# One block for the first load, the first norm and the first projections

**Profile.** The page is one execution under the profiler, slowest core; times in us unless marked ns, Lnnn a source line. Parts: engine busy times, 40 slices in busy tenths (PEclk is TensorE's granted clock), DMA queues, the critical chain, the costliest instruction groups (busy, mean ns, idle before and its releaser), DMA issues. The chain is left out here.

```text
span 2513.8 us, 34646 instructions
## 1 busy us (share of the span) xinstructions
PE 2411.1 (96%) x13815; PEld 2050.2 (82%) x13815; DVE 1750.4 (70%) x2026; ACT 1416.7 (56%) x1624; POOL 136.5 (5%) x176
## 2 busy tenths in 40 slices
PE   6999999999998999998999999999999999999997
PEld 6797789888777898787998888888888888888885
DVE  3357655544676555576545678898899888888987
ACT  4544544453454445433434547777777777777775
POOL 0102200000121000060000000000000000000000
PEclk9999999999999999899999989999999999999998
DMA  8243455533345555405556249999999999999997
GB/s 290 103 140 133 157 188 185 191 135 111 132 151 182 180 198 142 96 1 187 179 188 209 86 134 340 367 366 364 359 363 360 357 354 366 361 356 351 366 362 244
DMA packets 391568, 586.59 MB, mean 233 GB/s; under 512 B 21168, under 2 KB 284656, under 8 KB 391280
## 3 DMA queue, kind: packets, MB, share of 16 engines
q1 hardware_dynamic: 391408, 584.38, 68.7%
HBM read 580.14 MB, written 4.19 MB: 232 GB/s over the span
## 5 line engine op out<-in xcount | busy, mean ns | idle before, releaser
L3408 DVE TENSOR_TENSOR moe_low<-ring,moe_high 128x2048 fp32r<-128x2048 f32 x288 | 658.8, 2290 | 94.2 <-ACT moe_high L3368 90.8
L3368 ACT CAST moe_high<-ring 128x2048 fp32r<-128x2048 f32 x288 | 548.9, 1909 | 143.9 <-PE bank L3312 72.6
L3312 PE MATMUL bank<-moe_high,moe_xh 128*128 128x512 f32 x896 | 243.2, 393 | 1.0 <-PEq L3147 1.0
L3312 PE MATMUL bank<-moe_low,moe_xh 128*128 128x512 f32 x896 | 241.3, 391 | 0.0
L3312 PE MATMUL bank<-moe_high,moe_xl 128*128 128x512 f32 x896 | 240.7, 390 | 0.0
L3312 PEld LDWEIGHTS bank<-moe_high,moe_xh 128*128 128x128 f32 x896 | 168.0, 188 | 38.0 <-issue 1.1
L3312 PEld LDWEIGHTS bank<-moe_high,moe_xl 128*128 128x128 f32 x896 | 168.2, 188 | 37.1
L3312 PEld LDWEIGHTS bank<-moe_low,moe_xh 128*128 128x128 f32 x896 | 168.2, 188 | 37.1
L2079 DVE TENSOR_TENSOR chain_low<-ring,chain_high 128x2048 fp32r<-128x2048 f32 x48 | 110.0, 2292 | 115.7 <-ACT chain_high L2052 115.7
L2052 ACT CAST chain_high<-ring 128x2048 fp32r<-128x2048 f32 x44 | 84.2, 1913 | 139.9 <-PE bank L2023 106.0
L3318 PE MATMUL bank<-moe_high,moe_hh 128*128 128x512 f32 x448 | 128.5, 408 | 0.0
(11 more groups left out here) (518 smaller groups left out, 4860.4 us busy)
## 6 DMA issues: line engine op xcount, KB each, us to landing
ring<-in_moe_w_gate SPq DMA_DIRECT2D x199, 512.0 KB, 5.5
ring<-in_moe_w_up SPq DMA_DIRECT2D x199, 512.0 KB, 7.1
ring<-in_moe_w_down SPq DMA_DIRECT2D x95, 1024.0 KB, 7.5
ring<-in_w_in SPq DMA_DIRECT2D x22, 2048.0 KB, 8.1
ring<-in_w_down SPq DMA_DIRECT2D x14, 2048.0 KB, 7.8
ring<-in_w_up SPq DMA_DIRECT2D x10, 2048.0 KB, 8.1
xT<-in_moe_w_down SPq DMA_DIRECT2D x18, 1024.0 KB, 7.5
xT<-in_moe_w_gate SPq DMA_DIRECT2D x31, 512.0 KB, 5.5
```

The lines of the kernel that those rows point to most:

```text
L3312: mm = pe.matmul(core.banks[i % 2][:], (xl if other_low else xh)[:, place(m), 4 * part + c, :], wt[:, c, :], start=(part == 0 and j == 0 a ...
L3368: act.copy(unit(high, u), ring.raw(u)).then_inc(s["weight_high"], 1)
L3408: dve.tensor_tensor(unit(low, u), ring.raw(u), unit(high, u), ALU.subtract)\
```

**Timings so far.**

- time, median of 3 runs: 2517.83 us (2513.12 to 2519.05)
- span of the profiled execution (no further time is given for it): 2513.8 us
- PE busy over the span: 2411.1 us (96%)
- DVE busy, ACT busy: 1750.4 us (70%), 1416.7 us (56%)
- PE busy in 0 to 11.30 us: 0.00 us
- PE busy in 11.30 to 22.86 us: 3.68 us
- PE busy in 22.86 to 58.90 us: 35.36 us
- granted TensorE clock in each of the three: 1.00
- moved by DMA in each of the three: 302, 332, 261 GB/s
- wait of SP for the constants: 7.9 us

**Computes.**

```python
def _rmsnorm(x, g):
    xf = x.astype(jnp.float32)
    y = xf * lax.rsqrt(jnp.mean(xf * xf, axis=-1, keepdims=True) + NORM_EPS)
    return (y * g.astype(jnp.float32)).astype(x.dtype)
...
# first block, first layer: the normed rows go through w_in,
# whose first 3 x 512 columns are q, k and v of the first attention branch;
# attention, a gated sum of branches, an MLP follow, then a second layer,
# a gated delta net, a SwiGLU, a banded attention and a mixture of 8 experts
```

**Patch.** All of the start becomes one block of two parts. x comes in two transfers, one for each tile of tokens. The 128 columns of the constants that hold the identity come ahead of the rest, the first 256 columns of the first weight tile ahead of its other 256, and the rest of the constants behind the second weight tile. Each engine waits on a semaphore of what it uses. The warming of the square root reads a value that GpSimd writes, VectorE takes three of the four products with the gain (before, GpSimd took three), and row tile 0 goes through the root before ScalarE squares row tile 1. Within the projections TensorE and VectorE wait for the lead units, since no block's end stands between. SyncE waits for the last constants before it issues the third and fourth weight tiles.

```diff
-        self.w.wait(act, self.tile)
+        if self.there is None:
+            self.w.wait(act, self.tile)
+        else:
+            act.wait_ge(self.there, 16)
...
+class Start:
...
+    def load(self, sp):
+        core, s = self.core, self.s
+        for t in range(NT):
+            sp.dma_start(core.x[:, t, :], self.a["x"][0, t * P:(t + 1) * P, :]).then_inc(s[f"x{t}"], 16)
+        core.affine.fetch(sp, "mix0")
+        sp.dma_start(core.const("ident"), self.a["consts"][:, 0:P]).then_inc(s["ident"], 16)
+        chunks, parts = self.w.plan[0]
+        tile, cols = self.w.tile(0, chunks, BW), 2 * P
+        sp.dma_start(tile[:, :, 0:cols], parts[0][:, :, 0:cols]).then_inc(s["first_columns"], 16)
+        sp.dma_start(tile[:, :, cols:BW], parts[0][:, :, cols:BW]).then_inc(self.w.landed[0], 16)
+        self.w.load(sp, 1)
+        sp.dma_start(core.consts[:, P:], self.a["consts"][:, P:]).then_inc(s["consts"], 16)
...
+def first_norm_part(core, start, norm, lead, small_loads):
...
+    def sync_program(sp):
+        start.load(sp)
+        small_loads(sp)
+        norm.fetch(sp)
+        start.wait_consts(sp)
+
+    def pool_program(pool):
+        pool.memset(norm.warm, 1.0).then_inc(s["warm"], 1)
+        core.affine.wait(pool, norm.row)
+        pool.wait_ge(s["x1"], 16)
+        norm.gain(pool, 1, 0).then_inc(norm.s["gained"], 1)
+
+    def pe_program(pe):
+        pe.wait_ge(s["ident"], 16)
+        norm.turn_rows(pe)
+
+    def act_program(act):
+        act.wait_ge(s["warm"], 1)
+        act.activation(norm.warm, norm.warm, ACT.Sqrt)
+        for t in range(NT):
+            act.wait_ge(s[f"x{t}"], 16)
+            for half in range(2):
                 norm.squares(act, t, half, core.banks[4 + 2 * half + t][:])
...
+            norm.root(act, t)
+        act.wait_ge(norm.s["step"], 3)
+        act.mul(norm.dst[:, 0, :], core.flat_xT()[:, 0, :], norm.views["rstd"][:, 0, :]).then_inc(norm.s["normed0"], 1)
+        for u in range(2):
+            lead.high(act, u).then_inc(norm.s["led"], 1)
+
+    def dve_program(dve):
+        dve.wait_ge(s["x0"], 16)
+        core.affine.wait(dve, norm.row)
+        for half in range(2):
+            norm.step(norm.gain(dve, 0, half))
+        norm.first_part(dve, 0)
+        assert norm.invert(dve, 0) == 3
+        norm.first_part(dve, 1)
+        dve.wait_ge(s["x1"], 16)
+        norm.step(norm.gain(dve, 1, 1))
+        dve.wait_ge(norm.s["step"], norm.invert(dve, 1))
+        dve.wait_ge(norm.s["gained"], 1)
+        dve.tensor_scalar(norm.dst[:, 1, :], core.flat_xT()[:, 1, :], norm.views["rstd"][:, 1, :], None, ALU.mult)\
+           .then_inc(norm.s["normed1"], 1)
...
             if m >= lead:
                 pe.wait_ge(s["weight_high"], m - lead + 1)
+            elif joined:
+                x.wait_led(pe, m)
...
-                if m == 0 or units[u][1] == 0:
+                if m == lead or units[u][1] == 0:
                     w.wait(act, jobs[units[u][0]][0])
...
+    if first is None:
+        run(core, part)
+    else:
+        run_all(core, first, part)
...
-            sp.dma_start(core.x[:], a["x"].rearrange("o (t p) d -> p (o t) d", p=P)).then_inc(loaded, 16)
-            core.affine.fetch(sp, "mix0")
-            sp.dma_start(core.consts[:], a["consts"]).then_inc(loaded, 16)
-            w.load(sp, 0)
-            sp.wait_ge(loaded, 16 * 2)
```

More of the change, by code:

```diff
@@ L349, with __init__ @@
 class Lead:
-    def __init__(self, core, w, tile, raw, halves):
-        self.core, self.w, self.tile, self.raw, self.halves = core, w, tile, raw, halves
+    def __init__(self, core, w, tile, raw, halves, there=None):
+        self.core, self.w, self.tile, self.raw, self.halves, self.there = core, w, tile, raw, halves, there
     def high(self, act, u):
-        self.w.wait(act, self.tile)
+        if self.there is None:
+            self.w.wait(act, self.tile)
+        else:
+            act.wait_ge(self.there, 16)
         return act.copy(self.core.unit(self.core.high, u, self.raw(u), self.halves), self.raw(u))
@@ L361, in mlp_lead, with projection_lead @@
     return Lead(core, w, first, lambda u: w.tile(first, KC, BW)[:, :, u * 2 * P:(u + 1) * 2 * P], False)
-def projection_lead(core, w, first):
-    return Lead(core, w, first, lambda u: w.tile(first, KC, BW)[:, :, u * P:(u + 1) * P], True)
+def projection_lead(core, w, first, there=None):
+    return Lead(core, w, first, lambda u: w.tile(first, KC, BW)[:, :, u * P:(u + 1) * P], True, there)
 def idle_products(core, pe, bank, n):
@@ L627, in fetch, with __init__, wait_consts @@
             self.core.affine.fetch(sp, self.following)
[L630 to L647, removed]
-                norm.squares(act, t, half, core.banks[4 + 2 * half + t][:])
[L649 to L661, removed]
+class Start:
+    def __init__(self, core, a, w):
+        self.core, self.a, self.w = core, a, w
+        self.s = {n: core.sem(f"start_{n}") for n in ("x0", "x1", "ident", "consts", "first_columns", "warm")}
+    def load(self, sp):
[10 more added lines that the diff above has]
+        sp.dma_start(core.consts[:, P:], self.a["consts"][:, P:]).then_inc(s["consts"], 16)
+    def wait_consts(self, eng):
+        eng.wait_ge(self.s["consts"], 16)
@@ new lines, in first_norm_part @@
+def first_norm_part(core, start, norm, lead, small_loads):
+    s = start.s
+    def sync_program(sp):
[17 more added lines that the diff above has]
+            for half in range(2):
+                norm.squares(act, t, half, core.banks[4 + 2 * half + t][:])
+            norm.root(act, t)
[17 more added lines that the diff above has]
+           .then_inc(norm.s["normed1"], 1)
+    return Part(sync_program, pool_program, pe_program, act_program, dve_program)
@@ L817, in pair, with split_projection_part @@
     return core.banks[2 * (n % 2)], core.banks[2 * (n % 2) + 1]
-def split_projection_part(core, tag, w, jobs, x=None, first_bank=0, before=None, beside=None, angles=None, side=None):
+def split_projection_part(core, tag, w, jobs, x=None, first_bank=0, before=None, beside=None, angles=None, side=None,
+                          joined=False):
     nc = core.nc
@@ L966, in dve_program @@
                     dve.wait_ge(s["weight_high"], m - lead + 1)
+                elif joined:
+                    x.wait_led(dve, m)
                 dve.tensor_tensor(unit(core.low, u), raw(u), unit(core.high, u), ALU.subtract)\
@@ L977, in split_projection_part, with split_projection_stage @@
     return Part(sync_program, pool_program, pe_program, act_program, dve_program), s
-def split_projection_stage(core, *args, **kinds):
-    part, _ = split_projection_part(core, *args, **kinds)
-    run(core, part)
+def split_projection_stage(core, *args, first=None, **kinds):
+    part, _ = split_projection_part(core, *args, joined=first is not None, **kinds)
+    if first is None:
+        run(core, part)
+    else:
+        run_all(core, first, part)
 def copy(eng, core, out, in_):
@@ L1575, with __init__ @@
 class Angles:
-    def __init__(self, core, positions, cos, sin, tmp):
-        self.core, self.positions, self.cos, self.sin = core, positions, cos, sin
+    def __init__(self, core, start, positions, cos, sin, tmp):
+        self.core, self.start, self.positions, self.cos, self.sin = core, start, positions, cos, sin
         self.s = {n: core.sem(f"angle_{n}") for n in ("loaded", "step", "done")}
@@ L1601, in dve @@
         dve.wait_ge(s["loaded"], 16)
+        self.start.wait_consts(dve)
         then(dve.tensor_copy(posf, pos))
@@ L2197, in layers @@
     with core.semaphores() as of_branches:
+        start = Start(core, a, w)
         for i in range(DEPTH + 1):
@@ L2205, in layers @@
                             following=f"mlp{i}" if i < DEPTH else "ln00", order=Norm.BY_TOKENS)
-                lead = projection_lead(core, w, base) if i < DEPTH else projection_lead(core, gdn, 0)
+                there = None if i else start.s["first_columns"]
+                lead = projection_lead(core, w, base, there) if i < DEPTH else projection_lead(core, gdn, 0)
+                first_part = None
                 if i == 0:
-                    angles = Angles(core, a["positions"], core.cos, core.sin, core.angle_room)
+                    angles = Angles(core, start, a["positions"], core.cos, core.sin, core.angle_room)
                     def small_loads(sp):
-                        w.load(sp, 1)
                         angles.load(sp)
@@ L2215, in small_loads @@
                         core.band.load(sp)
-                    norm_stage(core, norm, lead, small_loads)
+                    first_part = first_norm_part(core, start, norm, lead, small_loads)
                 else:
@@ L2236, in layers @@
                         (base + 2, "N", BW, keep_N(core, v))], norm, 4,
-                        before=None if i else lambda sp: w.fill(sp, 2), angles=None if i else angles)
+                        before=None if i else lambda sp: w.fill(sp, 2), angles=None if i else angles, first=first_part)
```

(1 more changed line is left out.)

**After the run.** Run time stayed within half a per cent, down by 0.39%.

The changed kernel takes 2507.01 us (median of 6 runs, 2503.53 to 2510.60) against 2517.89 us (6 runs, 2513.12 to 2520.42) for the kernel before on the same chip. The ratio is 0.9961 with a 95% interval of 0.9950 to 0.9971, that is 9.8 us less, between 7.3 and 12.6.

What follows compares the result with a forecast made beforehand. The prediction took the gain's landing near 7.5 us to bound the norm, put the turning at 12.4 and the second unit near 19.1 instead of 28.77, and took 9.6 from 2517.8 for 2508.2 us, range 2502.5 to 2514.

Steps and rivals of the forecast that it cites:

- Where the change acts: In the head, where TensorE does almost nothing; from the second unit at 28.77 us it is 96% busy, so savings reach the end.
- The gain as the new bound: At the start of the norm: the gain's transfer, issued at 1.31 us, still lands near 7.5 and holds the norm.
- The norm's chain: From the gain's landing at 7.5 us to the scaling of row tile 0: the turning starts at 12.4 instead of 17.14.
- its terms of 1.34, 0.5, 1.7 and 1.13 us: In the norm: two products with the gain, first root 0.5, ScalarE's two squares and root 1.7, scaling of row tile 0 1.13.
- the two products with the gain on VectorE: In the norm after the gain lands: 0.67 us each, from 7.5 to 8.9.
- The end of the turning and the first unit: After the norm: turning ends at 16.1 us, x_high copies overlap it, first unit takes 2.9 from 16.2, second starts near 19.1.
- The saving of 9.6 us: At the start of the second unit: near 19.1 us against 28.77 before, a saving of 9.6 us.
- The third weight tile: In the later transfers: issued near 23 or 24 us, it should land about 32 and is wanted near 36.
- The way to a slower time that the prediction named: Behind the head: the longer row of transfers starves the projections or the queue, about 2522 us; chance of slower 0.04.

**Why the prediction was right.**

**Main cause of the outcome.** The kernel got 9.8 us faster because TensorE's dense work starts 9.0 us earlier: its second unit of weights runs from 19.80 us instead of 28.77, and afterwards it is as busy as before. With every wait and the new order of transfers but a block's end left between the norm and the projections, the kernel took 2518.02 us against 2519.03 for the kernel before, ratio 1.0002, with the second unit at 29.13: the norm was done 4 us earlier, and all engines then stood at the block's end until SyncE had issued its last small transfer at 22.9. With that block's end kept and only the small transfers issued behind it, the kernel took 2509.40 us and the second unit was at 22.13. So most of the gain is that nothing waits any more for SyncE's list; the block's end itself costs 2.3 us in the traces. With one block but the old order of transfers the kernel took 2511.54 us, with the second unit at 23.98, because the lead copies waited until 16.4 us for the whole first tile of weights. These last two times do not differ from that of the changed kernel by more than their intervals cover, so what the block's end itself (2.3 us) and the order of transfers (4.2 us) give is read from the traces alone.

**Where the change acts.** The prediction said that TensorE does almost nothing in the head, that from the second unit on it is bound by its own work, and that what the head gives reaches the end. That held: 9.0 us at the second unit, 9.8 (7.3 to 12.6) in the time.

**The gain as the new bound.** It was to land near 7.5 us and to hold the norm. It landed at 7.4, and VectorE's first product started at 7.49. With x back in one transfer nothing behind it came later (the turning at 12.92 against 13.05), so the split of x is not part of the result. But the gain holds the root only because VectorE's products with the gain stand ahead of the small operation that the root waits for: the squares were done at 5.83 and the root started at 9.96. The prediction took this order as given. With that operation first, the scaling of row tile 0 could start when the two products end, at 9.87 instead of 11.78, which is an estimate from these rows and was not tried.

**The norm's chain.** The turning was to start at 12.4 and started at 13.05. The prediction's sum had a slip of its own: 7.5 and its terms of 1.34, 0.5, 1.7 and 1.13 us give 12.2 and not 12.4. The term that was mis-sized is the two products with the gain on VectorE, put at 0.67 us each. They took 2.38 together. The view by source line of the changed kernel gives the least, the median and the most of each engine's product, in ns, over 7 to 12 us:

```profile
L505 DVE TENSOR_TENSOR xT<-x,affine_rows x3: 678/682/1779, 7.5 to 11.0; 128x512 f32<-128x512 f32 x3
L505 POOL TENSOR_TENSOR xT<-x,affine_rows x1: 1261/1261/1261, 7.5 to 7.5; 128x512 f32<-128x512 f32 x1
```

The first of VectorE's three, released by the same landing as GpSimd's, takes 1.78 us, and the others 0.68. It ends 0.55 us behind GpSimd's. In the kernel before VectorE's only product ran when GpSimd had finished, so its 0.67 us held no such wait. By the Trainium skill, "SBUF — State Buffer", section "Who interferes with whom", a VectorE instruction with two inputs in SBUF contends with a GpSimd instruction that reads SBUF, the shared ports are an exclusive lock, and the order of issue decides who blocks. The rows agree in this: GpSimd started at 7.46, 0.03 us ahead of VectorE, took 1.26 us (1.23 each for its three in the kernel before, with VectorE all but idle), and VectorE took 1.10 us longer than alone. It ended a little sooner than a full wait and a full product would give (0.55 and not 0.68 us behind GpSimd's end).

**The end of the turning and the first unit.** No block's end was to stand between, and the first unit was to take 2.9 us from 16.2. It took 3.44 from 16.36, and the second unit came at 19.80 and not at 19.1. The saving of 9.6 us was 9.0. Two errors partly cancelled: the turning came 0.65 us late, but the first product only 0.16, since it did not wait for the turning's end, which the prediction had put ahead of it. The prediction also had the reason for the shorter first unit only in part: it put the old one's 5.27 us down to copies that come late. In the kernel before, the second and the third pass of that unit are these:

```profile
25.57 1.91 PE L917 MATMUL bank<-x_high,chain_low 128*128 128x256 f32 x8
...
27.27 1.66 PE L917 MATMUL bank<-x_low,chain_high 128*128 128x256 f32 x8
```

The copies pace the first pass, but the second took 1.70 us with its operands there: 213 ns for 256 columns, 1.2 columns per ns, which is TensorE's lower clock of 1.2 GHz, and with one block and the old order of transfers the profile grants 0.50 in such a stretch (20 to 23 us). In the changed kernel products follow the turning without a gap and the second pass already takes 0.94 us, at the upper clock, and the third 0.95 instead of 1.50. With a block's end after the turning, TensorE idle for 0.93 us only, the second pass took 1.52. So some 1.3 of the 9 us come from the clock, which rose sooner where TensorE did not stand between the turning and the products.

**The transfers behind.** The third weight tile was to land about 32 and to be wanted near 36. It landed at 34.9, and ScalarE's first copy of it, at 37.01, waited for TensorE and not for it. The slack is 2 us and not 4, but it is there. The way to a slower time that the prediction named, the longer row of transfers starving the projections, did not happen.

**The time.** 2508.2 was predicted and 2507.01 measured. That the two agree to 1.2 us is in part luck, as the interval of the saving alone is 5 us wide and the trace has 9.0 us in the head. The profiled pair alone would have suggested 5.6 us: behind the head TensorE ran at 117.8 instead of 113.3 ns a product in longer stretches after the change than before, and its lower clock fell on products at 280 us.

**What to carry to other kernels.**

A block's end is as late as its latest engine, and that can be the engine that issues transfers: ask of every barrier when the last transfer ahead of it is issued, and move what nobody waits for soon behind it, or take the barrier out; with the norm early, moving the list alone brought the second unit from 29.13 to 22.13 us. Making one stage ready sooner gives nothing while the next stands behind such a barrier, so the barrier has to be looked at together with the stage. Before a transfer is split or moved to the front, look for the operand that lands last among those that the first instruction needs: here it was the gain, which is why the split of x bought nothing. Look also at what stands ahead of an operation on its own engine: the root did not need the gain and waited for it all the same, behind VectorE's products. The split of the weights bought 4.2 us by the traces, where the first 256 columns, which the next instruction needs, went ahead of the constants and of the rest of their tile. The difference of two profiled executions behind the head is not the price of a change: here it moved by 5 us with the pace and the clock of TensorE.

**What the runs showed of the hardware.**

- At the start a granted clock of 1.00 in the windows is not yet the full clock. They say 1.00 for the kernel before from 11.30 to 58.90 us, and its second pass, 25.57 to 27.27, has 213 ns from product to product where it has 113 ns from 28.77 on. The trace's own entries for the clock begin only at 28.5 us there, with the full clock, and a window shows 1.00 where there is no entry. In the changed kernel they begin at 17.3. In these two traces and in three of the other four the spacing of transposes and products goes from 213 to between 113 and 130 ns within 0.2 us of that first entry; in the fifth, one block with the old order, TensorE stood idle at it. The Trainium skill, "TensorE: Matmul & The Clock Gate", section "Wait — 56ns, not 53.3ns?", has products follow each other at columns over 1.2 GHz while the array is slow; for 256 columns that is an estimate of 213 ns from the page, and the traces agree.
- The clock at the first products goes with what TensorE did just before: in the two traces where the products follow the 16 transposes without a gap, the second pass takes 0.94 us; in those where it idled 0.9, 2.3, 2.7 and 7.7 us ahead of its first product, the second pass takes 1.52, 1.70, 1.70 and 1.71. In the one with 2.3 us the trace has the full clock from 16.6 us, with the transposes alone since 13.13, and the lower one again from 20.0 to 23.4. With 0.9, 2.7 and 7.7 us no entry stands at the end of the same transposes, and why not is open.
- At the full clock there are two paces of products, 113.3 and 117.8 ns for 256 columns, each held over tens of microseconds, in all six traces. What picks one is not known.
- Two transfers of 0.5 KB took SyncE 7.34 us to issue in the changed kernel, when two earlier transfers of 3.4 MB together had not landed; in the same list others of 1 to 8 KB took 0.4 to 1.2. What makes these two so long was not tried.
- GpSimd and VectorE, released by the same landing to read x and the gain, did not run side by side: 1.78 us against 0.68 for VectorE's product.
